# Hybrid decoder layer on eight cores: the memory-query weights get a landing place of their own, the stick-breaking values are summed by channel halves, a maximum moves ahead of a split, and weight products move ahead of score products

## Chip, cores and metric

One Trainium2 chip, all 8 cores, one launch. The metric is device time in microseconds, which is that of the slowest core. Times below are microseconds unless marked ns, counted from the start of the profiled span.

## What is computed

One layer: one input projection of x (2048 tokens, 1024 channels), three mixers on its columns, and an output projection with a layer norm.

```
proj = x @ w_in          # gq gk gv gg ga | sq sk sv sg | mq mg
o_gla = gated linear attention, chunks of 64, decay from log_sigmoid(ga @ w_a2 + b_a) / 16
o_sb  = stick-breaking attention: w[t,s] = sigmoid(z[t,s]) * prod_{s<j<t} sigmoid(-z[t,j]),  z = sq.sk / 8
o_mem = softmax(mq @ km^T / 8) @ vm,   km, vm = mem @ w_mem_kv     # 256 memory tokens, 4 heads
y = concat(o_gla*silu(gg), o_sb*silu(sg), o_mem*silu(mg)) @ w_out
out = LayerNorm(ALPHA * x + y)
```

## The kernel before, in words

**Tiling.** Each core owns 256 tokens (two tiles of 128) and walks back over the seven groups of 256 tokens before them (`NPRE` = 7; group j is used in the units n = 4j to 4j+3, one for each of the four stick-breaking heads). Every fp32 product is made in three passes of fp32r words: a value is rounded to a high word (ScalarE, `round_item`, L290, or L368 for x), the rest is the low word (VectorE, `split_item`, L416, or L503 for x), and TensorE takes hi*hi, hi*lo and lo*hi (`three_passes`).

**The opening stage, `project_own`.** TensorE makes ten units in a fixed order, `UNITS` = gk, ga, gq, mq, sq, gv0, km, vm, sv, sk (`run`, L553 on). Each is 48 matmuls of 128x256 (ga: 16), and takes turns on two PSUM banks, `v_ps` for the even ones and `kt_ps` for the odd ones; so gq is the `v_ps` of L608 and mq the `kt_ps` of L608 behind it, sv the `v_ps` of L598. A unit waits until its weights are split (`split_done`) and until its bank has been taken by VectorE or ScalarE. Smaller work is put between the halves of a unit by `work_before`: the decay logits (L616) in the middle of gq, the memory scores of tile 0 (`scores(0)`, L628) in the middle of sv, and in sk the turned probabilities (`turn_probs`, L635), the level products of the linear attention (`level_bank`, L658), `keys_queries` (L668), `turn_keys` (L676), `scores(1)` and `memory_output` (L646).

**Loads.** SyncE's queue issues all loads of this stage. First, without a wait: four quarters of x with gk's weights (L221), ga, the small decay weights, and gq in two halves. The rest follows `LOADS`; the n-th entry goes to slot n modulo 3 (`x_raw` 0, `x_raw` 1, `third_raw`) and waits until what lay in the slot three entries before has been split (L226 to L234). mq is the fourth entry (slot 0, behind the split of all x quarters), sq the fifth, gv0 the sixth, then mem, km, vm, wvka0, wvka1 (the two channel halves of the weights of sv, gk and ga for the earlier groups), wk and next (x of the first earlier group).

**VectorE's order** is a written-out list. Around the change: split gq1, add the bias to the decay logits (L513, waits for L616), split mq (L416), and the decay sums; later split wvka1, `multiply(0)`, `maxima(0)`, split wk, `overlay(0, 0, 2)`, `multiply(1)`, `same_token` (L543), the rest of `overlay(0, ...)`, split next, `maxima(1)`, `overlay(1, 0, 4)`, `take_memory(0)`, the rest of `overlay(1, ...)`, `take_memory(1)`. `maxima(s)` is one reduce over the scores (L444) and a tiny scaling (L447); ScalarE's exponentials of that tile (`exps`, L339) wait for it, `turn_probs(s)` waits for those, and ScalarE's `copy_probs(s)` (L347) and TensorE's `memory_output(s)` follow. `overlay` (L490, L485) copies level products into the attention matrix; `level_bank` reuses a PSUM bank once it has been overlaid.

**The second stage, `stick_prefix`.** Its blocks follow on every engine. TensorE starts with `products(1)`, 144 matmuls of the first earlier group (24 values, 48 keys, 24 gla, 24 values, 24 gla), of which `first[1]` = 24 come ahead of `scores(0)` and `scores(1)` (L1192, L1193; they need the own keys split and copied, L1005 and L1009). Then, for each unit n: `scores(n + 2)`, a part of the todo list, `turn(n)` (L1203, waits for `w_done`, VectorE's L1042), the other part, `weighted_sum(n - 1)`. `scores(n)` for n of 2 or more waits until ScalarE's two sigmoids of unit n - 2 are done (L879, L880, `sig_done`). GpSimd clears `k_lo`, `low_0` and `low_t` (L840 to L843) as soon as `scores(1)` of the memory part is done (`keys_free`). VectorE's `split_x` (L1000) releases the products of the next group, and `split_keys` (L1005, behind ScalarE's L889) the next group's scores.

Of the kernel before, what the change touches and what calls it, by code (L numbers as in the profile page):

```python
# [65 lines left out]
def project_own(nc, ins, ident, later, x_hi, x_lo, x_raw, wk, wvka, q_both, gate, gv, qs, att, kd, end_decay, mem_out, o_sb, state, scratch, units_ps, k_ps, block, sems):  # L66
# [20 lines left out]
    dram |= {"gv0": ins["w_gv"][0]} | {f"wvka{n}": ins["w_vka"][n] for n in range(2)}  # L87
    LOADS = ["x", "gk", "gq", *ITEMS[ITEMS.index("mq"):]]
    RS = 3
    NB = 2  # L90
    with ExitStack() as ctx:
# [16 lines left out]
        of_half = sb("of_half", [P, 2])  # L108
        same_token = third_raw[:, 0:TILES * W].rearrange("p (s c) -> p s c", s=TILES)
        gsum = logit  # L110
# [7 lines left out]
        probs = spare[:, 0:TILES * MEM_H * N_MEM].rearrange("p (s h m) -> p s h m", s=TILES, h=MEM_H)  # L118
        probsT = spare[:, TILES * MEM_H * N_MEM:][:, 0:MEM_H * MB * P].rearrange("p (j t) -> p j t", t=P)
        bank = ctx.enter_context(nc.psum_tensor("own_bank", [P, 5, BANK], F32))  # L120
        logit_ps, kq_ps = k_ps[:, :], k_ps[:, :]
# [5 lines left out]
        x_loaded, x_rounded, x_split = [sem(f"own_x_loaded{q}") for q in range(XQ)], sem("own_x_rounded"), sem("own_x_split")  # L127
        ga_loaded, dec_loaded, gq0_loaded = sem("ga_loaded"), sem("dec_loaded"), sem("gq0_loaded")
        loaded = [sem(f"own_loaded{s}") for s in range(RS)]
# [48 lines left out]
        def parts(name):  # L178

            if name == "ga":  # L180
                view = places(name)[0][:, 0:KC * P].rearrange("p (k c) -> p k c", c=P)
                return ga_raw[:, 0:KC * RANK].rearrange("p (k c) -> p k c", c=RANK), view[:, :, 0:RANK], view[:, :, RANK:2 * RANK]
            if name[:-1] in PIECES:
                unit_, n = name[:-1], int(name[-1])
                size = 2 * D // PIECES[unit_]
                raw = quarter_raw(n)[:, D // 2:] if unit_ == "gk" else raw_of(LOADS.index(unit_))[:, n * size:(n + 1) * size]
                return [raw, *(words[:, n * size:(n + 1) * size] for words in places(unit_))]
            raw = raw_of(LOADS.index(name))
            if name in ("mem", "next"):
                return raw[:, 0:2 * D], *(flat(x[:, MEM if name == "mem" else 1]) for x in (x_hi, x_lo))  # L190
            if name.startswith("wvka"):
                n = int(name[4:])
                return raw, *(flat(w[:, n * KC // 2:(n + 1) * KC // 2, :]) for w in wvka)
            return raw[:, 0:2 * D], *places(name)
# [23 lines left out]
        @block.sync  # L218
        def _(sp):
            for q in range(XQ):  # L220
                sp.dma_start(quarter_raw(q), ins["x_gk"][q]).then_inc(x_loaded[q], 16)  # L221
            sp.dma_start(ga_raw[:, :], ins["w_ga"]).then_inc(ga_loaded, 16)
            sp.dma_start(w2[:, :], ins["w_alpha2"]).then_inc(dec_loaded, 16)
            for n in range(2):
                sp.dma_start(parts(f"gq{n}")[0], dram[f"gq{n}"]).then_inc(loaded[2] if n else gq0_loaded, 16)
            for n, name in list(enumerate(LOADS))[RS:]:  # L226
                if n == RS:
                    sp.wait_ge(x_split, XQ)
                    sp.wait_ge(*split_done(f"gk{XQ - 1}"))
                elif LOADS[n - RS] == "gq":  # L230
                    sp.wait_ge(*split_done("gq1"))
                elif LOADS[n - RS] != "gk":
                    sp.wait_ge(*split_done(LOADS[n - RS]))
                sp.dma_start(raw_of(n)[:, 0:dram[name].shape[-1]], dram[name]).then_inc(loaded[n % RS], 16)  # L234
# [37 lines left out]
        def _(act):  # L272
            load_table(nc, EXP_LN_SET)

            def round_item(name):
                if name == "ga":
                    act.wait_ge(pads_set, 1)
                    act.wait_ge(ga_loaded, 16)
                elif name[:-1] == "gk":
                    act.wait_ge(x_loaded[int(name[-1])], 16)  # L280
                elif name == "gq0":
                    act.wait_ge(gq0_loaded, 16)
                else:
                    n = LOADS.index("gq" if name == "gq1" else name)

                    act.wait_ge(loaded[n % RS], (n // RS + (n % RS == 2)) * 16)
# [125 lines left out]
        def _(dve):  # L412
# [96 lines left out]
            split_item("gq1")  # L509
            dve.wait_ge(ga_loaded, 16)  # L510
            dve.wait_ge(logit_ready, 1)
# [31 lines left out]
            nc.vector.tensor_tensor(same_token, qk[:, :, 0:W], qk[:, :, W:2 * W], ALU.mult).then_inc(same_done, 1)  # L543
            overlay(0, 2, NL + 1)
            split_item("next")
            maxima(1)
            overlay(1, 0, 4)
# [5 lines left out]
        def _(pe):  # L553
            def run(name, *between):
# [8 lines left out]
                u = unit_at[name]  # L563
                for item in {"gk": (), "gq": ("gq0",), "km": ("mem", "km"), "sv": ("wvka0", "wvka1"), "sk": ("wk",)}.get(name, (name,)):
                    pe.wait_ge(*split_done(item))
# [13 lines left out]
                elif name == "gk":  # L579
                    for q in range(XQ):  # L580
                        pe.wait_ge(x_split, q + 1)
                        pe.wait_ge(*split_done(f"gk{q}"))
                        for a, n in ((a, n) for a in range(2) for n in range(KC // XQ)):
                            k, at_ = q * KC // XQ + n, (q * 2 + a) * KC // XQ + n
                            ws = (w[:, at_ * P:(at_ + 1) * P] for w in (whi, wlo))
                            for i, (w, x) in enumerate(three_passes(*ws, x_hi[:, at, k], x_lo[:, at, k])):
                                last = nc.tensor.matmul(acc[:, a * OWN:(a + 1) * OWN], w, x, start=(k == 0 and a == 0 and i == 0),
                                                        stop=(k == KC - 1 and a == 1 and i == 2), skip_group_check=True)
                elif name in ("vm", "gv0", "sv"):
                    for i in range(2):  # L590
                        for k in range(KC):
                            work_before(i, k)
                            if name == "sv":
                                ws = (w[:, k, 0:HW] for w in wvka)
                            else:
                                ws = (w[:, k * 2 * P:(k + 1) * 2 * P] for w in (whi, wlo))
                            for n, (w, x) in enumerate(three_passes(*ws, x_hi[:, at, k], x_lo[:, at, k])):
# [14 lines left out]
            def logits():  # L612
                pe.wait_ge(dec_loaded, 16)
                pe.wait_ge(*taken("ga"))
# [84 lines left out]
def stick_prefix(nc, ins, x_hi, x_lo, x_raw, wk, wvka, q_both, v_ps, kt_ps, ident, k_all, ga_all, o_sb, gate, w2_raw, w2, low_0, low_t, k_ps, block, sems, own):  # L699
# [13 lines left out]
    with ExitStack() as ctx:  # L713
# [101 lines left out]
        def _(sp):  # L815
            for n in range(1, NPRE + NG + 2):

                if n <= RS:
                    sp.wait_ge(*own["split_done"](("wvka1", "next")[n - 1]))
                elif n < NPRE + RS:  # L820
                    sp.wait_ge(x_split, QUARTERS * (n - RS))
                else:
                    sp.wait_ge(gw_split, n - NPRE - RS + 1)
# [39 lines left out]
        def _(act):  # L863
# [28 lines left out]
            def round_values(j):  # L892
                act.wait_ge(*((v_ready, j) if j else (own["acc_ready"], own["unit_at"]["sv"] + 1)))
                if j == 0:
                    act.wait_ge(own["m_done"], TILES)
                    act.wait_ge(own["kq_ready"], 1)
                    act.wait_ge(*own["split_done"]("wk"))
                if j >= 2:
# [224 lines left out]
        def _(pe):  # L1123
# [113 lines left out]
            todo = products(1)  # L1237
            first = [0, KC * 3, *(len(todo) - KC * 5 // 2 * (SB_H - 1 - n) for n in range(SB_H))]
            pe.wait_ge(*own["split_done"]("next"))
# [4 lines left out]
            for n in range(NUNIT):  # L1244
# [7 lines left out]
                else:  # L1252
                    todo = gate_products(h)
                half = len(todo) // 2 if n else len(todo) - KC * 3
                if n + 2 < NUNIT:
# [7 lines left out]
                if n == NUNIT - 2:  # L1263
                    turn_low(1)
                run(todo, 0, half)
                if n == NUNIT - 2:
# [808 lines left out]
```

## Time and profile before

| | |
|---|---|
| median of 3 runs | 377.33 us (377.33 to 377.59) |
| the profiled execution | 377.6 us |
| its span on the slowest core (core 2) | 375.9 us |
| spans of the eight cores | 373.5 to 375.9 us |
| busy on core 2: TensorE / VectorE / ScalarE / GpSimd | 354.3 / 278.3 / 217.6 / 28.5 us |
| TensorE's granted clock, by core | 0.994 to 0.996 |

The span runs from the first to the last instruction of one core; the execution's own time is 1.7 us more. The timeline shows each instruction with its start and length, and in brackets the idle time of its engine just before it and who ended it. Matmuls are pipelined: one of 256 columns is drawn 0.28 us long, and they start 0.12 us apart, so a drawn end lies 0.16 us past the moment at which the next could have started.

### The profile page before, as it was taken

Reading aid. Unit: us, or ns where it says so; the run is one execution under the profiler, and the core shown is the slowest. Engines: PE = TensorE matmul, PEld = TensorE weight load, DVE = VectorE, ACT = ScalarE, POOL = GpSimd, SP = SyncE. Lnnn points to the kernel's source line nnn. Section 1 sums busy time; section 2 is a strip of 40 time slices with the busy share of each in tenths; the row PEclk is TensorE's granted clock in tenths of the full one; section 3 lists DMA queues with packets and bytes.
Section 4 is the critical chain, followed back from the end, with each engine's and each line's share of the span. In section 5 each row is a group of like instructions: output and inputs, shape, how many; then the busy total and the mean of one; then the engine's idle time right before and its main releaser. Section 6 shows DMA issues by size and latency. Waiting matters only on the chain.

```text
span 375.9 us, 7033 instructions; the slowest of 8 cores (373.5 to 375.9 us)
## 1 busy us (share of the span) xinstructions
PE 354.3 (94%) x2824; PEld 345.1 (92%) x2824; DVE 278.3 (74%) x498; ACT 217.6 (58%) x391; POOL 28.5 (8%) x48
## 2 busy tenths in 40 slices
PE   1989989998999999999999999999999999999991
PEld 1889989988999999999999999999999999998881
DVE  2768988965797777676785865967877678787856
ACT  3567699673565445455445546446677887766401
POOL 8500000211200000000000000000120000100002
PEclk9999999999999999999999999999999999999998
DMA  6888862030002030200303003333235699900002
GB/s 188 220 276 266 295 229 112 2 124 2 2 14 100 2 112 2 87 26 2 112 2 112 3 2 112 113 113 112 95 132 158 224 316 317 317 15 2 0 0 112
DMA packets 6961, 41.61 MB, mean 111 GB/s; under 512 B 897, under 2 KB 1170, under 8 KB 2578
## 3 DMA queue, kind: packets, MB, share of 16 engines
q1 hardware_dynamic: 6498, 40.13, 32.2%
q10 hardware_dynamic: 432, 1.05, 0.7%
q8 instruction: 22, 0.36, 0.4%
q14 instruction: 9, 0.07, 0.1%
HBM read 40.13 MB, written 1.05 MB: 110 GB/s over the span
## 4 chain that ended last, share of the span: by engine, by line
PE 71%; DVE 12%; ACT 7%; DMA 6%; issue 3%; SPq 0%; DVEq 0%; ACTq 0%
PE kt_ps L1177 14%; PE v_ps L1177 12%; PE mt L1605 10%; PE k_ps L1177 9%; PE mix_bank L1933 6%; PE ob L1215 3%; PE tb L1203 3%; DMA x_raw<-in_x_gk 2%; DMA x_raw<-in_w_own 2%; DMA x_raw<-in_w_vka 2%; PE kt_ps L608 2%; DVE x_lo L416 2%; PE zs L1192 2%; PE cum L1591 2%; PE zs L1193 2%
## 5 line engine op out<-in xcount | busy, mean ns | idle before, releaser
L879 ACT ACTIVATE beta<-zs 128x512 f32<-128x512 f32 x32 | 19.1, 598 | 54.1 <-PE zs L1193 50.0
L1049 DVE TENSOR_TENSOR wT_lo<-tb,wT_hi 128x512 fp32r<-128x512 f32 (+2 forms) x36 | 21.8, 616 | 32.1 <-ACT wT_hi L913 31.8
L1035 DVE TENSOR_TENSOR_SCAN prod<-keep,carry 128x256 f32<-128x256 f32 x56 | 38.9, 736 | 0.0
L913 ACT ACTIVATE wT_hi<-tb 128x512 fp32r<-128x512 f32 (+2 forms) x36 | 19.0, 540 | 30.8 <-PE tb L1203 30.7
L1177 PE MATMUL k_ps<-wvka_hi,x_hi 128*128 128x272 f32 x112 | 33.3, 297 | 0.0
L1177 PE MATMUL kt_ps<-x_hi,wk_hi 128*128 128x256 f32 x112 | 32.3, 288 | 0.2 <-DVE x_lo L1000 0.2
L1605 PE MATMUL mt<-kd_hi,x_hi 128*128 128x256 f32 x112 | 31.9, 285 | 0.6 <-DVE kd_lo L1484 0.6
L1177 PE MATMUL k_ps<-wvka_lo,x_hi 128*128 128x272 f32 x112 | 32.4, 290 | 0.0
L1177 PE MATMUL k_ps<-wvka_hi,x_lo 128*128 128x272 f32 x112 | 32.3, 288 | 0.0
L1177 PE MATMUL v_ps<-wvka_hi,x_hi 128*128 128x256 f32 x112 | 32.1, 287 | 0.1
L1177 PE MATMUL kt_ps<-x_hi,wk_lo 128*128 128x256 f32 x112 | 31.7, 283 | 0.0
L1177 PE MATMUL kt_ps<-x_lo,wk_hi 128*128 128x256 f32 x112 | 31.7, 283 | 0.0
L1605 PE MATMUL mt<-kd_hi,x_lo 128*128 128x256 f32 x112 | 31.7, 283 | 0.0
L1605 PE MATMUL mt<-kd_lo,x_hi 128*128 128x256 f32 x112 | 31.7, 283 | 0.0
L1177 PE MATMUL v_ps<-wvka_hi,x_lo 128*128 128x256 f32 x112 | 31.5, 281 | 0.0
L1177 PE MATMUL v_ps<-wvka_lo,x_hi 128*128 128x256 f32 x112 | 31.4, 281 | 0.0
L1605 PEld LDWEIGHTS mt<-kd_hi,x_hi 128*128 128x128 f32 x112 | 21.4, 191 | 0.9 <-issue 0.9
L1177 PEld LDWEIGHTS kt_ps<-x_hi,wk_hi 128*128 128x128 f32 x112 | 21.4, 191 | 0.4 <-DVE x_lo L1000 0.4
L1042 DVE TENSOR_TENSOR prod<-beta,prod 128x512 f32<-128x512 f32 (+2 forms) x36 | 21.7, 612 | 0.0
L1605 PEld LDWEIGHTS mt<-kd_lo,x_hi 128*128 128x128 f32 x112 | 21.4, 191 | 0.0
L1605 PEld LDWEIGHTS mt<-kd_hi,x_lo 128*128 128x128 f32 x112 | 21.4, 191 | 0.0
L1177 PEld LDWEIGHTS v_ps<-wvka_hi,x_hi 128*128 128x128 f32 x112 | 21.2, 189 | 0.3 <-issue 0.3
(351 smaller groups left out, 1228.0 us busy)
## 6 DMA issues: line engine op xcount, KB each, us to landing
x_raw<-in_xT SPq DMA_DIRECT2D x7, 1024.0 KB, 5.2
x_raw<-in_x_pre SPq DMA_DIRECT2D x7, 1024.0 KB, 7.6
x_raw<-in_w_gate SPq DMA_DIRECT2D x4, 1024.0 KB, 4.9
wo_raw<-in_w_out SPq DMA_DIRECT2D x4, 1024.0 KB, 10.6
x_raw<-in_w_vka SPq DMA_DIRECT2D x2, 1056.0 KB, 7.7
x_raw<-in_x_gk SPq DMA_DIRECT2D x4, 512.0 KB, 7.8
x_raw<-in_w_own SPq DMA_DIRECT2D x2, 1024.0 KB, 9.9
third_raw<-in_w_own SPq DMA_DIRECT2D x2, 512.0 KB, 10.8
```

Source lines behind the costliest of these rows:

```text
L416: nc.vector.tensor_tensor(lo, raw, hi.bitcast(F32), ALU.subtract).then_inc(split, 1)
L608: last = nc.tensor.matmul(acc[:, a * OWN:(a + 1) * OWN], w, x, start=(k == 0 and n == 0), stop=(k == KC - 1 and n == 2))
L879: nc.scalar.activation(beta[:, s], z, ACT.Sigmoid, scale=SCALE)
L913: last = nc.scalar.activation(wT_words(0, n)[:, i, first:], turned_words()[:, i, first:], ACT.Copy)
L1035: last = nc.vector.tensor_tensor_scan(prod[:, s, t, 0:seen(j, t)][:, ::-1], k, k, 1.0 if j == 0 else before[:, t, :], ALU.mult, ALU.bypass)
L1042: last = nc.vector.tensor_tensor(prod[:, s, tiles, 1:keys + 1], beta[:, ring, tiles, 0:keys], prod[:, s, tiles, 1:keys + 1], ALU.mult)
L1049: last = nc.vector.tensor_tensor(wT_words(1, n)[:, i, first:], turned_words()[:, i, first:], wT_words(0, n)[:, i, first:].bitcast(F32), AL ...
L1177: last = nc.tensor.matmul(out, a, b, start=start, stop=stop)
L1203: last = nc.tensor.transpose(tb[:, at:at + P], prod[:, n % PROD, t, 1 + i * P:1 + (i + 1) * P], ident[:])
L1215: last = nc.tensor.matmul(ob[:, h, first:], v_both[:, j % 2, i, h, :, :].rearrange("p b d -> p (b d)"), wT_words(part, n)[:, i, first:], s ...
L1605: last = nc.tensor.matmul(mt[:, k, :], x, kd, start=(p == 0 and i == 1 and k % 2 == 0 and n == 0), stop=(p == NPRE - 1 and i == 1 and k % ...
L1933: last = nc.tensor.matmul(y_ps(s, c), g, w, start=(n == 0 and i == 0), stop=(n == KC - 1 and i == 2))
```

## The change

- **Loads.** mq leaves the three slots: it lands in `spare` (a part of `k_all`, unused until the memory probabilities are written there), and its load is issued right behind gq's halves, without a wait, with a semaphore of its own. All later entries move up one slot: sq takes the place in the queue that mq had, gv0 no longer waits for the split of gq1, and mem waits for that of gq1 and no longer for that of mq. next lands in `third_raw`, so `same_token` moves to `spare`. In `stick_prefix` the loads of groups 2 and 3 wait for the splits of wk and wvka1 (before: wvka1 and next), and ScalarE's `round_values(0)` for that of next (before: wk).
- **Semaphores.** `ga_loaded` and `dec_loaded` become one, so ga's users wait for the small decay weights too.
- **sv.** The unit is summed by channel halves: for each half of the channels both tiles, the wait for wvka1 between the halves.
- **VectorE.** `maxima(1)` comes ahead of split next.
- **Filler.** 30 matmuls of `products(1)` come ahead of `scores(0)` (before: 24), and in unit 0 eight of the rest ahead of `scores(2)`; `turn(0)` still follows 60 of the 144.

```diff
-    LOADS = ["x", "gk", "gq", *ITEMS[ITEMS.index("mq"):]]
+    LOADS = ["x", "gk", "gq", *ITEMS[ITEMS.index("sq"):]]
...
-        same_token = third_raw[:, 0:TILES * W].rearrange("p (s c) -> p s c", s=TILES)
+        same_token = spare[:, TILES * MEM_H * N_MEM + MEM_H * MB * P:][:, 0:TILES * W].rearrange("p (s c) -> p s c", s=TILES)
...
-            raw = raw_of(LOADS.index(name))
+            raw = spare if name == "mq" else raw_of(LOADS.index(name))
...
-            sp.dma_start(ga_raw[:, :], ins["w_ga"]).then_inc(ga_loaded, 16)
-            sp.dma_start(w2[:, :], ins["w_alpha2"]).then_inc(dec_loaded, 16)
+            sp.dma_start(ga_raw[:, :], ins["w_ga"]).then_inc(ga_dec_loaded, 16)
+            sp.dma_start(w2[:, :], ins["w_alpha2"]).then_inc(ga_dec_loaded, 16)
             for n in range(2):
                 sp.dma_start(parts(f"gq{n}")[0], dram[f"gq{n}"]).then_inc(loaded[2] if n else gq0_loaded, 16)
+            sp.dma_start(parts("mq")[0], dram["mq"]).then_inc(mq_loaded, 16)
...
             overlay(0, 2, NL + 1)
+            maxima(1)
             split_item("next")
-            maxima(1)
             overlay(1, 0, 4)
...
+                elif name == "sv":
+                    for half in range(2):
+                        pe.wait_ge(*split_done(f"wvka{half}"))
+                        for i in range(2):
+                            work_before(half, i * KC // 2)
+                            for k in range(half * KC // 2, (half + 1) * KC // 2):
+                                ws = (w[:, k, 0:HW] for w in wvka)
+                                for n, (w, x) in enumerate(three_passes(*ws, x_hi[:, at, k], x_lo[:, at, k])):
+                                    last = nc.tensor.matmul(acc[:, i * 2 * P:(i + 1) * 2 * P], x[:, i * P:(i + 1) * P], w,
+                                                            start=(k == 0 and i == 0 and n == 0),
+                                                            stop=(k == KC - 1 and i == 1 and n == 2), skip_group_check=True)
...
-                    sp.wait_ge(*own["split_done"](("wvka1", "next")[n - 1]))
+                    sp.wait_ge(*own["split_done"](("wk", "wvka1")[n - 1]))
...
-                    act.wait_ge(*own["split_done"]("wk"))
+                    act.wait_ge(*own["split_done"]("next"))
...
-            first = [0, KC * 3, *(len(todo) - KC * 5 // 2 * (SB_H - 1 - n) for n in range(SB_H))]
+            first = [0, KC * 15 // 4, *(len(todo) - KC * 5 // 2 * (SB_H - 1 - n) for n in range(SB_H))]
...
-                half = len(todo) // 2 if n else len(todo) - KC * 3
+                half, ahead = len(todo) // 2 if n else len(todo) - KC * 3, 0 if n else KC
+                run(todo, 0, ahead)
                 if n + 2 < NUNIT:
                     scores(n + 2)
...
-                run(todo, 0, half)
+                run(todo, ahead, half)
```

## Rows read from the trace of the kernel before

**Rows 1.** The page: each engine's busy time, share of the span, instructions.
```profile
PE 354.3 (94%) x2824; PEld 345.1 (92%) x2824; DVE 278.3 (74%) x498; ACT 217.6 (58%) x391; POOL 28.5 (8%) x48
```

**Rows 2.** Spans of the cores (span, mean granted clock).
```profile
core 5: 373.5 us, clock 0.996
...
core 7: 374.7 us, clock 0.996
```

**Rows 3.** Timeline, TensorE, core 2, 24 to 96 us (start, length, operation [idle before]).
```profile
24.65 0.28 PE L608 MATMUL v_ps<-x_hi,wvka_lo 128*128 128x256 f32 x1
26.02 0.39 PE L608 MATMUL kt_ps<-x_hi 128*128 128x256 f32 x1 [1.09 <-DVE x_lo L416]
...
56.17 0.35 PE L598 MATMUL v_ps<-wvka_hi,x_hi 128*128 128x256 f32 x1 [1.09 <-DVE wvka_lo L416]
...
78.66 1.09 PE L635 MATMUL own_bank<-ident,k_all 128*128 128x128 f32 x8 [0.75 <-ACT k_all L339]
...
80.82 0.61 PE L658 MATMUL own_bank<-gate,fac 128*128 128x128 f32 x4
...
81.54 2.00 PE L646 MATMUL own_bank<-state,k_all 128*128 128x64 f32 x16
...
88.67 0.35 PE L1192 MATMUL zs<-k_both,q_both 128*128 128x256 f32 x1 [0.52 <-issue]
...
90.56 0.39 PE L1192 MATMUL zs<-k_both,q_both 128*128 128x256 f32 x1 [0.70 <-ACT keep L880]
...
95.45 0.49 PE L1203 MATMUL tb<-ident,prod 128*128 128x128 f32 x3
```

**Rows 4.** Timeline, TensorE, core 5: the first matmul of mq's unit.
```profile
24.93 0.39 PE L608 MATMUL kt_ps<-x_hi 128*128 128x256 f32 x1 [0.18 <-DVE x_lo L416]
```

**Rows 5.** Timeline, TensorE, core 7: the same matmul.
```profile
26.00 0.39 PE L608 MATMUL kt_ps<-x_hi 128*128 128x256 f32 x1 [0.44 <-DVE x_lo L416]
```

**Rows 6.** Timeline, ScalarE, core 2: rounding of gq1, mq and sq.
```profile
15.81 1.06 ACT L290 ACTIVATE wvka_hi<-third_raw 128x1024 fp32r<-128x1024 f32 x1 [0.18 <-DMA third_raw<-in_w_own]
21.73 1.92 ACT L290 ACTIVATE x_hi<-x_raw 128x2048 fp32r<-128x2048 f32 x1 [4.85 <-DMA x_raw<-in_w_own]
...
26.10 1.91 ACT L290 ACTIVATE wvka_hi<-x_raw 128x2048 fp32r<-128x2048 f32 x1 [0.61 <-DMA x_raw<-in_w_own]
```

**Rows 7.** Timeline, VectorE, core 2: the splits of mq and of wvka1.
```profile
23.68 2.29 DVE L416 TENSOR_TENSOR x_lo<-x_raw,x_hi 128x2048 fp32r<-128x2048 f32 x1 [0.81 <-ACT x_hi L290]
...
53.71 2.36 DVE L416 TENSOR_TENSOR wvka_lo<-x_raw,wvka_hi 128x2112 fp32r<-128x2112 f32 x1 [0.75 <-ACT wvka_hi L290]
```

**Rows 8.** Timeline, VectorE, core 7: the split of mq.
```profile
23.66 2.29 DVE L416 TENSOR_TENSOR x_lo<-x_raw,x_hi 128x2048 fp32r<-128x2048 f32 x1 [0.17 <-ACT x_hi L290]
```

**Rows 9.** Timeline, TensorE, core 2: the last unit, for the spacing (chain of waits, merged).
```profile
271.14 5.77 PE v_ps L1177 x48
```

**Rows 10.** Timeline, VectorE, core 2: scaling of tile 0, maxima of tile 1, an overlay.
```profile
61.98 0.17 DVE L447 TENSOR_SCALAR top<-top 128x4 f32<-128x4 f32 x1
...
74.46 1.21 DVE L444 TENSOR_REDUCE top<-own_bank 128x4 f32<-128x1024 f32 x1
75.71 0.93 DVE L447 TENSOR_SCALAR top<-top 128x4 f32<-128x4 f32 x1
...
78.01 0.90 DVE L490 COPY_PREDICATED att<-level_mask,own_bank 128x256 f32<-128x256 int32 x2 [0.87 <-PE own_bank L658]
```

**Rows 11.** Timeline, GpSimd, core 2: its memsets.
```profile
72.98 1.95 POOL L840 MEMSET k_lo<- 64x1024 f32 x2 [57.65 <-PE own_bank L628]
...
75.45 1.17 POOL L843 MEMSET low_words<- 113x1280 f32 x1
```

**Rows 12.** Timeline, ScalarE, core 2: the first exponential of tile 1.
```profile
76.67 0.47 ACT L339 ACTIVATE k_all<-own_bank,top 128x256 f32<-128x256 f32 x1 [2.32 <-DVE top L447]
```

**Rows 13.** Timeline, VectorE, core 2: weights of unit 0, keys of the first earlier group.
```profile
93.16 0.62 DVE L1042 TENSOR_TENSOR prod<-beta,prod 128x128 f32<-128x128 f32 x2
...
98.63 1.39 DVE L1005 TENSOR_TENSOR k_lo<-kt_ps,k_both 64x512 fp32r<-64x512 f32 x2 [1.45 <-ACT k_both L889]
```

More of the change, by code:

```diff
@@ L127, in project_own @@
         x_loaded, x_rounded, x_split = [sem(f"own_x_loaded{q}") for q in range(XQ)], sem("own_x_rounded"), sem("own_x_split")
-        ga_loaded, dec_loaded, gq0_loaded = sem("ga_loaded"), sem("dec_loaded"), sem("gq0_loaded")
+        ga_dec_loaded, gq0_loaded, mq_loaded = sem("ga_dec_loaded"), sem("gq0_loaded"), sem("mq_loaded")
         loaded = [sem(f"own_loaded{s}") for s in range(RS)]
@@ L277, in round_item @@
                     act.wait_ge(pads_set, 1)
-                    act.wait_ge(ga_loaded, 16)
+                    act.wait_ge(ga_dec_loaded, 32)
                 elif name[:-1] == "gk":
@@ L282, in round_item @@
                     act.wait_ge(gq0_loaded, 16)
+                elif name == "mq":
+                    act.wait_ge(mq_loaded, 16)
                 else:
@@ L509, in _ @@
             split_item("gq1")
-            dve.wait_ge(ga_loaded, 16)
+            dve.wait_ge(ga_dec_loaded, 32)
             dve.wait_ge(logit_ready, 1)
@@ L563, in run @@
                 u = unit_at[name]
-                for item in {"gk": (), "gq": ("gq0",), "km": ("mem", "km"), "sv": ("wvka0", "wvka1"), "sk": ("wk",)}.get(name, (name,)):
+                for item in {"gk": (), "gq": ("gq0",), "km": ("mem", "km"), "sv": (), "sk": ("wk",)}.get(name, (name,)):
                     pe.wait_ge(*split_done(item))
@@ L588, in run @@
                                                         stop=(k == KC - 1 and a == 1 and i == 2), skip_group_check=True)
-                elif name in ("vm", "gv0", "sv"):
+                elif name == "sv":
[9 more added lines that the diff above has]
+                                                            stop=(k == KC - 1 and i == 1 and n == 2), skip_group_check=True)
+                elif name in ("vm", "gv0"):
                     for i in range(2):
@@ L592, in run @@
                             work_before(i, k)
[L593 to L596, printed above, removed]
+                            ws = (w[:, k * 2 * P:(k + 1) * 2 * P] for w in (whi, wlo))
                             for n, (w, x) in enumerate(three_passes(*ws, x_hi[:, at, k], x_lo[:, at, k])):
@@ L612, in logits @@
             def logits():
-                pe.wait_ge(dec_loaded, 16)
+                pe.wait_ge(ga_dec_loaded, 32)
                 pe.wait_ge(*taken("ga"))
```

## Prediction, made before the changed kernel was built or run

> **What bounds the kernel now.** I read the page first: TensorE is busy for 354.3 of 375.9 us [rows 1], so a gain can only be idle time of TensorE that goes away, or work taken from it. The change takes no matmul away: 48 in sv as before, 144 in the first earlier group as before. So the second view is the timeline of TensorE on the slowest core, core 2, where the reader should look at the brackets [rows 3]. Between 24 and 91 us there are five large ones, and the change has an edit for each: 1.09 ahead of mq's unit, 1.09 ahead of sv, 0.75 ahead of `turn_probs(1)`, 0.52 ahead of `scores(0)`, 0.70 ahead of `scores(2)`. A bracket counts from the drawn end of the matmul before; matmuls start 5.77 / 48 = 0.12 apart [rows 9] and are drawn 0.28 long [rows 3], so the next could have started 0.16 earlier, and each stall is worth its bracket plus 0.16.
>
> The third view is the other cores [rows 2], since the time is that of the slowest. Core 5 starts mq's unit at 24.93 and ends at 373.5: 348.6 from there on [rows 2, 4]. Core 7 starts it at 26.00 and ends at 374.7: 348.7 [rows 2, 5]. Core 2 starts it at 26.02 and ends at 375.9: 349.9, which is 348.6 and the 1.25 of sv's stall [rows 3]. So the cores differ by when mq's unit starts and whether sv waits, and by nothing else that matters. Core 5 already is what the first two edits aim at: its mq unit waits 0.18 and its end shows no loss at sv.
>
> **mq's early load.** On core 2 the chain ahead of mq's unit is: load landed, rounding on ScalarE at 21.73 after 4.85 idle [rows 6], split on VectorE at 23.68 after 0.81 idle [rows 7], TensorE at 26.02. Rounding of gq1, the load just ahead, starts at 15.81 [rows 6]; mq comes 5.92 later since its load was issued only when x had been split. sq, queued directly behind mq, is rounded 4.37 after it [rows 6]. With mq queued directly behind gq1, I take the same 4.37: rounding at 20.2. The ends are 21.73, as now, and anything earlier; earlier than 20.9 is worth nothing, for VectorE comes to mq's split only when the bias of the decay logits is added, at 23.68 - 0.81 = 22.87 [rows 7], and rounding to split takes 23.68 - 21.73 = 1.95. From split to TensorE it is 26.02 - 23.68 = 2.34, so the unit starts at 22.87 + 2.34 = 25.21: a gain of 0.81, not of 1.25. On core 7 the split waits only 0.17 [rows 8], so the same edit gains 0.17 there; its unit starts at 25.83.
>
> In SyncE's queue sq takes mq's place behind the same wait, gv0 and mem are issued earlier, and all land behind mq in order; none gates TensorE now. The loads of the second and third earlier groups change their waits, and their words are used tens of microseconds later: nothing. ga waits for the small decay weights too; they are the next load of the same queue and are ahead of gq's halves, for which ScalarE then waits anyway: nothing, and if that cover were gone the price is bounded by the same wait for gq.
>
> **sv by halves.** TensorE could start sv at 56.17 - 1.25 = 54.92, less 0.81, so 54.11. Its first half needs wvka0 alone. wvka1's split ends at 53.71 + 2.36 = 56.07 [rows 7], and 24 matmuls take 24 x 0.12 = 2.88, to 56.99: even if ScalarE and VectorE came no earlier, the second half does not wait. Gain 1.25 on core 2; on cores 5 and 7, by the constant 348.6, about nothing. TensorE is then 2.06 ahead of the trace on core 2; that what follows keeps up, core 5 shows, which runs at that pace already.
>
> **maxima(1) ahead of split next.** `scores(1)` is done at 72.98, the moment GpSimd's memsets start on it [rows 11]. VectorE is then free, having finished tile 0's overlays. The reduce takes 1.21 [rows 10], so the scaling starts at about 74.22. Alone it takes 0.17 [rows 10]. In the trace of before the second one took 0.93, from 75.71 to 76.64 [rows 10], and GpSimd's last memset ended at 76.62 [rows 11]: it was held until then. Now it meets the k_lo memsets, which end at 72.98 + 1.95 = 74.93. So the scaling ends between 74.4 and 74.95; I take 74.95. The exponentials, at 76.67 now [rows 12], start then, and `turn_probs(1)` follows 78.66 - 76.67 = 1.99 later, at 77.0. TensorE comes to it at 78.66 - 0.91 = 77.75, so the whole 0.91 is gained, with 0.75 to spare. The Trainium skill, page SBUF — State Buffer, section Who interferes with whom, says that GpSimd and a VectorE operation in a two-port mode exclude each other, and that the second to issue is blocked for one whole instruction of the other. By that the scaling is let in after the second k_lo memset and the 0.91 stands; the trace of before can't tell it from a hold through the whole series, because the memset that it met there was the last.
>
> Queued behind `maxima(1)` is split next, now from 74.95 to 77.24 (2.29, by the same size in [rows 7]), then two overlays in 0.90 [rows 10], to 78.14. The level products that wait for those come to TensorE after `turn_probs(1)`, at 77.75 + 1.09 = 78.84 [rows 3]: covered by 0.7. With the probabilities copied earlier, `memory_output(1)` needn't wait either: it starts at 81.54, the products before it are drawn to 80.82 + 0.61 = 81.43 [rows 3], so 0.11 + 0.16 = 0.27 more.
>
> **Filler.** `scores(0)` gets its keys for 88.67; TensorE was free at 88.67 - 0.68 = 87.99. Six more matmuls take it to 88.71, 0.04 past the need. Eight ahead of `scores(2)` take that from its free slot, 90.56 - 0.86 = 89.70, to 90.70, 0.14 past its need of 90.56. Then 22 matmuls instead of 36 stand ahead of `turn(0)`: 95.45 - 90.56 - 14 x 0.12 = 3.21, so `turn(0)` comes at 93.91 instead of 95.45 [rows 3]. Its input is ready at 93.16 + 0.62 = 93.78 plus the 0.04 [rows 13]. It fits, barely; gain 1.54. All later parts keep their order: the keys of the first earlier group end 12 matmuls behind `turn(0)`, as before.
>
> **The sum.** Core 2: 0.81 + 1.25 + 0.91 + 0.27 + 1.54 = 4.78, so 371.1. Core 7: 0.17 + 0.91 + 0.27 + 1.54 = 2.89, so 371.8. The slowest core changes: core 7 sets the end, and the time falls by 375.9 - 371.8 = 4.1, not by 4.78. The profiled execution took 377.6; 377.6 - 4.1 = 373.5. The median of the runs, 377.33, lies 0.27 below the profiled execution, so I forecast 373.2.
>
> **Rivals.**
> - GpSimd holds the scaling through all its memsets, to 76.64 as in the trace of before. Then the exponentials start where they do now, 0.91 and 0.27 are lost, and the time is 373.2 + 1.18 = 374.4. For it: the 0.93 of [rows 10]. Against it: the memsets are four instructions. I give it 0.12.
> - The filler's 1.54 is given back. From the first earlier group's keys on, VectorE runs a dense chain (split keys, split x, weights), and the products of the next group wait for the last split of x. If that chain started no earlier, TensorE would wait there: 373.2 + 1.54 = 374.7. Against it: the chain's start at 98.63 waited 1.45 for ScalarE's words of those keys [rows 13], so it moves with TensorE. 0.12.
> - mq lands no earlier (21.73 again). Core 2 then loses 0.81 and stands at 371.9, core 7 loses 0.17: 373.4. It would hardly show in the time, only in the row. 0.04.
> - The other side: mq's 1 MB does not stay behind the quarters of x, gk and gq but takes turns with them on the same DMA engines, so that the first units start late. Its place is the first 12 us; its price is at most one such load, 4.37 to 5.92 [rows 6]. Core 7 would end at 376.2 to 377.7, the median at 377.6 to 379.1. It decides from a delay of 4.1 on. Against it: gq1, mq and sq, queued together or in turn, land one after the other [rows 6]. 0.04.
> - The edits remove stalls that other work fills at once, no change: 0.02.
>
> **How the numbers follow.** The forecast holds 0.66: 373.2, by itself 372.3 to 373.9 (core 2's 371.1 as the slowest, or the mq and scaling terms a little short). The range reaches up to the two cases that lose a term: 372.3 to 374.9. A measurement of this kernel can tell about 0.2% (0.75 us) from no change; every case but the last two is faster by more: faster 0.94, same 0.02, slower 0.04.
>
> **What would show it.** In the timeline of TensorE: mq's unit at 25.2 to 25.8 on every core with a bracket near 0.2, ended by VectorE's split directly behind L513; no bracket ahead of sv's first or second half, `turn_probs(1)`, `scores(0)` or `scores(2)`; `turn(0)` behind `w_done` by 0 to 0.2. In VectorE's: L447 of tile 1 no longer than 0.8. In the view of cores: spans closer together than the 2.4 of now, and another core slowest. A bracket of over 0.5 ahead of `turn_probs(1)` would show the first rival, one of over 0.5 at the first matmul of the second earlier group's products the second. A first split of x that starts later than now would show the last, and the forecast wrong.

## The result, and the profile after

The change is faster, by less than forecast: median 374.85 us of five runs against 377.54 of the kernel before, ratio 0.9924, 95% interval 0.9898 to 0.9951. In a later set it measured 0.9916 (0.9893 to 0.9939). Forecast was 373.2, a ratio of 0.989; the range 372.3 to 374.9 is 0.987 to 0.994, so the result lies just inside its upper end. (A sixth run took 413 with the clock of one die at 0.82 to 0.86; runs like it are left out of the ratios, and of the medians here and below.) The profiled execution took 376.07, with a span of 374.4 on core 7.

First the view of the cores (span, mean granted clock), three of eight:

```profile
core 0: 371.9 us, clock 0.996
...
core 6: 371.1 us, clock 0.994
core 7: 374.4 us, clock 0.992
```

The forecast had core 7 as the slowest at 371.8, and in this execution it is the slowest, but at 374.4 (in the other four runs it is core 3 or 4). Where the 2.6 are is seen in its timeline of TensorE, the places of [rows 3] and [rows 5] one after the other (start, length, operation [idle before]):

```profile
19.99 0.36 PE L619 MATMUL v_ps<-x_hi,wvka_hi 128*128 128x256 f32 x1 [1.99 <-DVE qk L439]
...
28.89 0.39 PE L619 MATMUL kt_ps<-x_hi 128*128 128x256 f32 x1 [0.18 <-DVE x_lo L419]
...
57.78 0.28 PE L600 MATMUL v_ps<-wvka_hi,x_hi 128*128 128x256 f32 x1
...
79.29 1.04 PE L646 MATMUL own_bank<-ident,k_all 128*128 128x128 f32 x8
...
81.50 0.59 PE L657 MATMUL own_bank<-state,k_all 128*128 128x64 f32 x4
...
85.36 0.36 PE L1188 MATMUL v_ps<-wvka_hi,x_hi 128*128 128x256 f32 x1 [0.44 <-DVE v_both L1025]
...
88.98 0.28 PE L1203 MATMUL zs<-k_both,q_both 128*128 128x256 f32 x1
...
90.90 0.29 PE L1203 MATMUL zs<-k_both,q_both 128*128 128x256 f32 x1
...
94.08 0.55 PE L1214 MATMUL tb<-ident,prod 128*128 128x128 f32 x3
```

Nearly all is as forecast from the second row down: 0.18 ahead of mq's unit, no bracket ahead of sv, `turn_probs(1)`, `memory_output(1)`, `scores(0)`, `scores(2)` and `turn(0)`. From mq's unit to the end it is 374.4 - 28.89 = 345.5; the forecast's 371.8 - 25.83 is 346.0. But the unit starts at 28.89 where it was to start at 25.83, and two brackets are new. The first is the 1.99 ahead of gq's unit, which was no item of the prediction at all. (VectorE's L439 is named, the copy of gk's result; it stands behind the split of gq0 on VectorE, so what came late is gq0.) The second is the 0.44 ahead of `products(1)`.

ScalarE of the same core shows when gq0, gq1 and mq arrived; the first line is gq0 in the kernel before:

```profile
15.02 1.06 ACT L290 ACTIVATE wvka_hi<-third_raw 128x1024 fp32r<-128x1024 f32 x1 [2.12 <-DMA third_raw<-in_w_own]
```
```profile
16.86 1.06 ACT L293 ACTIVATE wvka_hi<-third_raw 128x1024 fp32r<-128x1024 f32 x1 [3.35 <-DMA third_raw<-in_w_own]
18.12 1.06 ACT L293 ACTIVATE wvka_hi<-third_raw 128x1024 fp32r<-128x1024 f32 x1 [0.20 <-DMA third_raw<-in_w_own]
20.60 1.91 ACT L293 ACTIVATE x_hi<-k_all 128x2048 fp32r<-128x2048 f32 x1 [1.42 <-DMA k_all<-in_w_own]
```

gq0 is 1.84 later than before, and mq follows gq1 by only 2.48, not 4.37. The three loads still land in the order of issue, but part of mq's bytes moved before gq0 was complete. The bytes show it. On core 7 before, up to gq0's landing, and after, up to gq0's landing (stretch, busy time of the engines, granted clock, DMA share, GB/s):

```profile
0.00:15.00 15.00, 6.47 (x36) 6.50 (x37) 5.84 (x14) 6.08 (x10) 13.00 (x29) 1.00 0.78 214
```
```profile
0.00:16.80 16.80, 9.52 (x56) 9.46 (x57) 5.81 (x14) 6.19 (x10) 13.36 (x30) 1.00 0.86 237
```

214 GB/s for 15.0 us are 3.2 MB, 237 for 16.8 are 4.0 MB. The same loads had been issued ahead of gq0; 0.8 MB more were moved before it was complete.

The trace also keeps the single packets, and they tell the loads apart: gq's are of 4096 bytes (a row of a 128x1024 half), mq's of 8192 (a row of 128x2048). When gq0 was complete on core 7, 79 of mq's 128 packets had ended, 0.65 MB. On the other cores it was 21 (core 6, where gq0 landed first, at 15.02) to 60; in the kernel before, where mq is issued at 13.7, it was none on this core. And a load raises its semaphore in 16 steps, of which its users wait for the last. gq0's first step is no later than before (13.03 against 13.59 on core 7), its last is at 16.84 and not 15.00, and mq's first, at 17.07, lies behind it, as on every core. So the early load didn't hold up gq0 as a whole: it moved while some parts of gq0 were done and others were not, and those others came late.

The second part of the delay is the clock. Core 7, behind its 1.99 of idle, and core 0, behind 2.03:

```profile
20.00:22.00 2.00, 2.00 (x10) 2.00 (x11) 1.29 (x2) 1.40 (x1) 0.00 (x0) 0.57 0.93 295
22.00:24.00 2.00, 2.00 (x13) 2.00 (x12) 0.00 (x0) 0.51 (x1) 0.00 (x0) 0.58 1.02 258
```
```profile
20.00:22.00 2.00, 2.00 (x18) 1.87 (x16) 0.17 (x1) 1.37 (x1) 0.00 (x0) 1.00 0.99 299
```
```profile
18.86 0.36 PE L619 MATMUL v_ps<-x_hi,wvka_hi 128*128 128x256 f32 x1 [2.03 <-DVE qk L439]
...
26.27 0.39 PE L619 MATMUL kt_ps<-x_hi 128*128 128x256 f32 x1 [0.18 <-DVE x_lo L419]
```

On core 7 (two lines) the granted clock is 0.57 and 0.58 in these stretches, on core 0 (third line) it stays at 1.00. gq's unit and what stands in it take 28.89 - 19.99 = 8.90 on core 7 and 26.27 - 18.86 = 7.41 on core 0: a fall to the lower of the two levels (1.2 of 2.4 GHz) cost 1.49 there. It fell on three of the eight cores (2, 4 and 7).

Last the move of `maxima(1)`: VectorE and GpSimd of core 7, to be read beside [rows 10, 11]:

```profile
74.50 1.23 DVE L447 TENSOR_REDUCE top<-own_bank 128x4 f32<-128x1024 f32 x1 [0.56 <-PE own_bank L639]
75.76 0.74 DVE L450 TENSOR_SCALAR top<-top 128x4 f32<-128x4 f32 x1
75.83 2.29 DVE L419 TENSOR_TENSOR x_lo<-third_raw,x_hi 128x2048 fp32r<-128x2048 f32 x1
...
84.53 0.68 DVE L1025 TENSOR_TENSOR v_both<-v_ps,v_both 128x512 fp32r<-128x512 f32 x1
```
```profile
74.52 1.95 POOL L851 MEMSET k_lo<- 64x1024 f32 x2 [59.17 <-PE own_bank L639]
76.53 0.53 POOL L853 MEMSET low<- 113x512 f32 x1
```

The scaling ended at 75.76 + 0.74 = 76.50; the two memsets of k_lo ended at 74.52 + 1.95 = 76.47, and two more followed them. So it was let in between two instructions of GpSimd. The Trainium skill, page SBUF — State Buffer, section Who interferes with whom, has it that whoever issues first holds the shared ports for its whole instruction, and that the other is blocked. Here the trace agrees, with 0.74 against 0.17 alone [rows 10], and shows that the hold ends with one instruction and not with the series.

### The profile page after: what moved, and what is told of

Read it like the earlier page. It is cut to its first block, busy times and chain, and to the rows that moved or that the text cites. A ratio compares the mean times of both kernels' runs of the same rounds, so it can differ in the third digit from the quotient of the medians.

```text
span 374.4 us, 7034 instructions; the slowest of 8 cores (371.1 to 374.4 us)
## 1 busy us (share of the span) xinstructions
PE 355.7 (95%) x2824; PEld 347.8 (93%) x2824; DVE 277.4 (74%) x498; ACT 217.6 (58%) x391; POOL 28.5 (8%) x48
## 4 chain that ended last, share of the span: by engine, by line
PE 82%; DVE 9%; DMA 3%; ACT 2%; issue 2%; SPq 1%; DVEq 0%; ACTq 0%
PE kt_ps L1188 14%; PE v_ps L1188 12%; PE mt L1617 10%; PE k_ps L1188 9%; PE mix_bank L1945 6%; PE v_ps L619 4%; DMA third_raw<-in_w_own 3%; PE ob L1226 3%; PE tb L1214 3%; PE kt_ps L609 3%; PE kt_ps L619 3%; PE cum L1603 2%; PE zs L1203 2%; PE zs L1204 2%; PE own_bank L669 2%
```

## The experiments

**What the early load does.** Theory 1: mq, issued fourth, shares the DMA engines with gq's halves; gq0 is late, TensorE idles ahead of gq, and on some cores its clock falls. Rivals: gq is late for another reason, or the early load is a gain and the other edits are not. Four kernels, on one chip.

`mq_after_x`: the changed kernel with one line more.

```diff
+            sp.wait_ge(x_loaded[XQ - 1], 16)
             sp.dma_start(parts("mq")[0], dram["mq"]).then_inc(mq_loaded, 16)
```

> The changed kernel, with one wait more: the load of mq is issued only when the last quarter of x has landed (about 11 to 12 us instead of 5.5). Theory 1 (mq's bytes, queued early, take turns with gq's two halves, gq0 lands 1 to 2 us later, TensorE idles ahead of gq and in some cores its clock falls): gq0 is back at 14.4 to 15.3, the bracket ahead of gq is under 0.9, mq's unit starts at 24.9 to 25.8 on every core, the part from there to the end is 345.5 to 346.1 as in the changed kernel, and the time is 372.7 to 373.7, about 1 to 2 us below the changed kernel. Theory 2 (gq is late for another reason, such as the place where mq lands or the merged semaphore): gq0 stays at 15.5 to 16.8 and the time at 374.3 to 376.2.

Measured: 373.41, ratio 0.9923 (0.9908 to 0.9938). The time is as theory 1 has it, but the ratio, to the kernel before of the same chip, is that of the change (0.9924): times don't tell the two apart, rows do. They are as expected only in part: gq0 landed at 14.0 to 15.9 by core, five brackets ahead of gq are over the 0.9 that theory 1 allowed, mq's unit started at 24.6 to 27.1, and core 1 still shows the stall:

```profile
19.07 0.36 PE L620 MATMUL v_ps<-x_hi,wvka_hi 128*128 128x256 f32 x1 [1.98 <-DVE qk L440]
```

When x's last quarter has landed, gq's halves are still under way, so issuing mq then is still too early. The clock fell on no core, in spite of the 1.98. (The 27.1, on core 6, is not gq's: gq0 landed at 14.8 there, and TensorE had waited 1.20 in gk's unit for a late quarter of x and gk.)

`mq_after_gq0`: the same line with `gq0_loaded`.

> The changed kernel, with the load of mq issued only when gq's first half has landed (about 15 us). Theory 1: gq0 at 14.4 to 15.0, gq1 at most 0.3 later than before, mq lands at 20.5 to 22, its unit starts at 25.0 to 26.5 by core, sv does not wait on any core, time 373.0 to 374.2. Theory 2: as the changed kernel, 374.3 to 376.2.

Measured: 373.62, ratio 0.9925 (0.9911 to 0.9939); gq0 at 13.9 to 14.8, mq's unit at 24.5 to 25.9, no wait ahead of sv on any core, as theory 1 expected (mq's unit somewhat earlier). mq still lands in its new place and the merged semaphore is still there, so neither made gq late. With gq back in time, mq itself is now late on some cores (1.3 ahead of its unit on core 5).

`early_mq_alone`: the loads, slots and semaphores of the change on the kernel before, nothing else.

> Only the loads of the change (mq in its own place, issued fourth, the other loads moved up); sv by tiles, maxima behind split next and the filler as before. Theory 1: gq0 lands at 15.0 to 16.8, mq's unit starts at 25.6 to 28.9 by core, the part from there to the end stays at 348.6, so the slowest core ends at 375 to 377.5 and the time is 376.5 to 379: from 1 us faster to 1.5 slower than before. If an early mq is a gain by itself, as the prediction's sum had it: 376.0 to 376.6, with every core's mq unit at 24.9 to 25.8.

Measured: 377.84, ratio 1.0031 (1.0015 to 1.0048): slower than before, inside what theory 1 allowed. gq0 at 12.9 to 16.3, mq's unit at 24.3 to 26.9 (25.5 as a mean, and 25.6 in the trace of before, so in this one execution the rows don't show the loss), and from there to the end 348.6 to 349.3. Cores 0, 1 and 3 wait 1.4 to 2.2 ahead of gq, and three cores (0, 3, 4) wait 0.46 to 0.77 ahead of sv again. Core 1, with the longest wait:

```profile
18.48 0.36 PE L611 MATMUL v_ps<-x_hi,wvka_hi 128*128 128x256 f32 x1 [2.20 <-DVE qk L439]
```

`others_no_mq`: the kernel before with sv by halves, `maxima(1)` moved and the filler; its loads untouched.

> The change without its loads: sv by halves, maxima(1) ahead of split next, and the filler, with the loads and slots of before. Theory 1: gq0 at 14.4 to 15.0 as before, mq's unit at 24.9 to 26.3 by core, no wait at sv, the part from there to the end 345.5 to 346.1, slowest core 371.2 to 372.2, time 372.9 to 373.9: faster than the whole change. If the early mq is what the gain rests on: slower than the whole change, 375.5 or more.

Measured: 373.25, ratio 0.9915 (0.9901 to 0.9929), time and rows as theory 1 expected or up to 0.7 earlier: gq0 at 13.7 to 14.6, mq's unit at 24.4 to 25.7, to the end 345.5 to 345.6. This alone gives at least what the whole change gives. Core 7 of it, the same two matmuls as at the top:

```profile
16.97 0.36 PE L616 MATMUL v_ps<-x_hi,wvka_hi 128*128 128x256 f32 x1 [0.66 <-DVE qk L436]
...
24.36 0.39 PE L616 MATMUL kt_ps<-x_hi 128*128 128x256 f32 x1 [0.18 <-DVE x_lo L416]
```

**What each of the other edits is worth.** `others_no_mq` with one edit undone at a time; since start-up noise moves mq's unit by a microsecond or two between cores and executions (it starts at 27.95 on core 3 of no_halves and at 27.70 on core 4 of no_filler, where x came late without an early mq), the stretch from there to the end tells more than the time.

`no_halves`:

```diff
-                elif name == "sv":
-                    for half in range(2):
...
-                elif name in ("vm", "gv0"):
+                elif name in ("vm", "gv0", "sv"):
```

> The kernel others_no_mq (the change without its loads) with sv by tiles again. Theory (the halves pay only on cores whose wvka1 is split late, through late loads): the cores whose mq unit starts by 25.0 end as in others_no_mq, 345.5 to 345.8 after it; those where it starts at 25.3 or later wait 0.5 to 1.1 ahead of sv. Slowest core 371.5 to 372.5, ratio 0.992 to 0.996 to the kernel before, that is 0.2 to 1.2 us slower than others_no_mq. Rival (the halves save the same on every core): all cores at 346.5 or more.

Measured: 374.27, ratio 0.9924 (0.9908 to 0.9939). Every core lost something, 0.15 to 1.0, so the sizes are as the theory has them and the rule for which core isn't: core 2, whose mq unit started early, at 24.67, waited the longest.

```profile
PE v_ps L598 <- DVE wvka_lo L416: 0.9, 1, 0.9
```

`no_maxima`:

```diff
-            maxima(1)
             split_item("next")
+            maxima(1)
```

> others_no_mq with maxima(1) behind split next again. By the prediction's terms 0.91 + 0.27 = 1.18 comes back; the new wait of 0.44 for VectorE's split of the own values should shrink in exchange, but the slack of 0.41 that scores(0) has behind its keys goes first: the part from mq's unit to the end 346.3 to 346.8, ratio 0.9935 to 0.9955. Rival (the hold by GpSimd's memsets makes the move worthless): within 0.2 of others_no_mq.

Measured: 374.19, ratio 0.9936 (0.9915 to 0.9958). To the end it is 346.7 to 346.9, 1.25 more than in others_no_mq, at the upper end of what was expected; the wait ahead of `turn_probs(1)` is back whole, and the rival (a hold that makes the move worthless) falls.

```profile
PE own_bank L643 <- ACT k_all L339: 0.8, 1, 0.8
```

`no_filler`:

```diff
-            first = [0, KC * 15 // 4, *(len(todo) - KC * 5 // 2 * (SB_H - 1 - n) for n in range(SB_H))]
+            first = [0, KC * 3, *(len(todo) - KC * 5 // 2 * (SB_H - 1 - n) for n in range(SB_H))]
...
-                half, ahead = len(todo) // 2 if n else len(todo) - KC * 3, 0 if n else KC
-                run(todo, 0, ahead)
+                half = len(todo) // 2 if n else len(todo) - KC * 3
```

> others_no_mq with 24 matmuls ahead of scores(0) and none ahead of scores(2). By the prediction's term 1.54 comes back: the part from mq's unit to the end 346.9 to 347.2, brackets of 0.1 to 0.6 ahead of scores(0) and 0.70 ahead of scores(2), ratio 0.995 to 0.9965. Rival (the gain is given back at the next group's products, which wait for the split of x): within 0.2 of others_no_mq.

Measured: 374.19, ratio 0.9943 (0.9923 to 0.9964). To the end it is 346.6 to 346.8, 1.15 more: not 1.54, less than the expected 346.9 to 347.2, and not given back either. Its waits on core 0 show why:

```profile
PE zs L1200 <- ACT keep L888: 0.7, 1, 0.7
PE v_ps L1185 <- DVE v_both L1022: 0.4, 1, 0.4
```

0.70 ahead of `scores(2)` is back, with its 0.16 that is 0.86. Ahead of `scores(0)` only 0.29 is: it starts 59.66 behind mq's unit, 0.43 earlier than with six matmuls more (0.72) ahead of it. The 0.44 that `products(1)` now waits for VectorE have eaten the rest of that room; 0.86 and 0.29 are the 1.15.

`values_first` tests this: `others_no_mq` with VectorE's last `take_memory` behind `split_values(0)`.

```diff
             overlay(1, 4, NL + 1)
-            take_memory(1)
+            late_take.append(lambda: take_memory(1))
...
             split_values(0)
+            own["late_take"][0]()
             split_keys(0)
```

> others_no_mq with one VectorE step moved: the last take_memory goes behind the split of the own values, for which the products of the first earlier group wait 0.44 in the changed kernel. Theory: the step is 0.6 long, so that wait goes; scores(0) has 0.41 of slack behind its keys, so TensorE gains 0.4: the part from mq's unit to the end 345.1 to 345.2, ratio 0.990 to 0.991. Rival: scores(0) or turn(0) waits for VectorE by as much, and nothing changes.

Measured: 372.79, ratio 0.9898 (0.9881 to 0.9915). To the end it is 345.1 to 345.2, as expected, and of the waits of TensorE between 30 and 112 us on its slowest core one is left:

```profile
PE kt_ps L1188 <- DVE x_lo L1010: 0.2, 1, 0.2
```

The stretches from the first matmul of mq's unit, in us, on cores of each profile without a stall at sv or a fall of the clock in between (`scores` and `turn` are those of `stick_prefix`):

| kernel | sv | turn_probs(1) | memory_output(1) | scores(0) | turn(0) | end |
|---|---|---|---|---|---|---|
| before | 29.04 | 51.54 | 54.42 | 61.55 | 68.34 | 348.6 |
| the change | 28.90 | 50.40 | 52.61 | 60.09 | 65.19 | 345.5 |
| others_no_mq | 28.90 | 50.40 | 52.62 | 60.09 | 65.20 | 345.5 |
| no_maxima | 28.90 | 51.31 | 54.20 | 61.38 | 66.49 | 346.8 |
| no_filler | 28.89 | 50.39 | 52.61 | 59.66 | 66.44 | 346.7 |
| values_first | 28.89 | 50.40 | 52.62 | 59.67 | 64.85 | 345.2 |

**The change once more, the dose, and the mended version**, on one chip.

> The changed kernel once more, on the same chip as the three that follow. Theory (mq queued early delays gq's halves): gq0 lands at 15.0 to 16.9, brackets of 0.7 to 2.3 ahead of gq, on some cores TensorE's granted clock at its lower level just behind; the slowest core 372 to 374.5, ratio 0.990 to 0.995.

Measured: 373.92, ratio 0.9916 (0.9893 to 0.9939). gq0 at 14.5 to 15.8, brackets ahead of gq of 0.31 to 1.79, mq's unit at 25.1 to 26.4, slowest span 371.8. All of these lie lower than expected, if only in part, and the clock fell on no core, against the expectation; on core 7 of the first profile the fall alone was 1.49 of the 2.6 between the slowest spans, 374.4 and 371.8.

> others_no_mq once more, on the same chip as change_again. Theory: below change_again by 0.5 to 2.0 us. Rival (the early load is worth nothing either way): within 0.3 us of it.

Measured: 372.93, ratio 0.9904 (0.9874 to 0.9934). mq's unit starts at 24.4 to 25.6, 0.78 earlier than in change_again as a mean over the cores (25.03 against 25.81), and the slowest span is 371.1 against 371.8. The medians differ by 0.99, as expected, but the intervals of the ratios overlap. The spans of all cores in all runs decide it, since their mean varies less than the slowest one. It is 371.3 in change_again (371.0 to 371.5 by run) and 370.7 in others_again (370.5 to 370.9); in the first set of the change it was 372.2. On the chip of the first four kernels it is 374.8 in early_mq_alone and 374.0 in the kernel before. So the early load costs about 0.7 as a mean over the cores, with the other edits or without them. Issued behind x's last quarter it still costs some (mq_after_x 371.0), behind gq0 nothing (mq_after_gq0 370.7, others_no_mq 370.7).

`half_mq_early`:

```diff
-            sp.dma_start(parts("mq")[0], dram["mq"]).then_inc(mq_loaded, 16)
+            sp.dma_start(parts("mq")[0][:, 0:D], dram["mq"][:, 0:D]).then_inc(mq_loaded, 16)
+            sp.wait_ge(gq0_loaded, 16)
+            sp.dma_start(parts("mq")[0][:, D:2 * D], dram["mq"][:, D:2 * D]).then_inc(mq_loaded, 16)
```

> The changed kernel with the load of mq in two halves: the first issued fourth, as in the change, the second when gq's first half has landed. Dose of the suspected cause: theory says that gq0 lands about half as late as in change_again against 14.4 (14.7 to 15.7), brackets ahead of gq of 0.3 to 1.3, time between change_again and the kernel that issues all of mq behind gq0: 373.3 to 374.5 on the scale of a kernel before of 376.9. Rival (any early extra load delays gq0 alike, whatever its size): as change_again.

Measured: 374.36, ratio 0.9930 (0.9902 to 0.9958). gq0 landed at 14.5 to 15.2, between the two, as the dose has it (as a mean 14.83; 14.28 in others_again, 15.25 in change_again); the brackets ahead of gq reach 1.71. The time is no better than the change's, because now mq's second half is late too: four cores wait 1.1 to 2.0 ahead of mq's unit. Core 6, with its clock just behind:

```profile
27.07 0.38 PE L621 MATMUL kt_ps<-x_hi 128*128 128x256 f32 x1 [1.95 <-DVE x_lo L421]
```
```profile
29.00:31.00 2.00, 2.00 (x12) 2.00 (x11) 2.00 (x2) 2.00 (x4) 0.00 (x0) 0.50 0.13 53
```

There and on core 4 (1.80 idle) the granted clock fell to 0.50, and sv came 30.4 behind mq's unit and not 28.9: 1.5 again. Behind the 1.70 of core 3 it stayed up.

`gq0_and_values` joins `mq_after_gq0` and `values_first`.

> Two mends together: all of mq issued when gq's first half has landed (in its own place, as the change has it), and VectorE's last take_memory behind the split of the own values. Theory: mq's unit at 24.5 to 25.9 and 345.1 to 345.2 from there to the end, ratio 0.989 to 0.991, the fastest of the four.

Measured: 372.95, ratio 0.9902 (0.9875 to 0.9929), mq's unit at 24.4 to 26.1, 345.1 to 345.3 to the end: as expected in its rows and in its ratio. It has the lowest ratio of its four, by little. With `values_first` (0.9898) it is the fastest of this study, both ahead of the change in the estimate (0.9916 and 0.9924); the intervals overlap, but the mean spans don't (370.2 to 370.8 by run, and 371.0 to 371.5 in change_again).

## Why the prediction was right, and where it was not

- **TensorE's stalls are what the change is worth, and the slowest core decides.** Right: busy time stayed (354.3 and 355.7). That core 7 was the slowest is luck: it was so by its late gq0 and its clock, and in the other runs it is another core. The starts of mq's unit, which the forecast took as fixed by core, change with every execution.
- **maxima(1) and memory_output(1), 0.91 + 0.27.** The mechanism is right and the size somewhat low: by the table, without sv's 0.14, `turn_probs(1)` came forward by 1.00 and `memory_output(1)` by 1.67, where 0.91 and 1.18 were forecast. By no_maxima it is 1.25. The scaling took 0.74 up to the end of the first pair of memsets, as forecast.
- **sv by halves, 1.25 on core 2, nothing on cores 5 and 7.** The mechanism is right, and it isn't nothing elsewhere: 0.15 to 1.0 by no_halves, and 0.14 in the table where sv had no stall before.
- **Filler, 1.54.** Mis-sized: 1.15. The step that failed is "TensorE was free at 87.99": pulling the work before `products(1)` forward by 1.67 made TensorE arrive ahead of `split_values(0)`, so 0.44 became a new wait, and the room ahead of `scores(0)` shrank from 0.68 to 0.29. The prediction asked what VectorE owed to `turn_probs(1)` and `memory_output(1)`, and not what it owed to the next unit. values_first gives 0.4 of it back.
- **mq's early load, 0.81 on core 2 and 0.17 on core 7.** Wrong in sign. The step that failed is "With mq queued directly behind gq1, I take the same 4.37", with "all land behind mq in order; none gates TensorE now": it priced what mq does to its own landing, and nothing that it does to the loads ahead. mq did land early enough, VectorE's L513 was the limit as said, and the 0.18 stood on every core; but gq0 came up to 1.8 later and L513 with it. The rival on the other side named this mechanism, with x as its place, a delay of 4.1 as the point where it decides and a late first split of x as its sign; it had 0.04. What was held against it, that gq1, mq and sq land one after the other, is so in every trace and doesn't speak against it: loads that land in order can still share the time. Its place was gq, its size up to 1.8, and on three cores a fall of the clock added 1.5. x was not late: on core 7 gk's unit started at 7.28, and at 8.53 before. The trace of before held the sign: on core 7, 3.2 MB had been moved when gq0 landed, and the quarters of x with gk's weights, the decay weights and gq0 are 2.7 MB, so nearly all of gq1 (0.5 MB) had moved ahead of gq0's end there already. The Trainium skill, page DMA: Bandwidth & Descriptors, section Queues, rings and completion order, says that completion is not first in, first out per issuing engine. No run here shows that of whole loads (gq0, gq1 and mq complete in the order of issue on every core); the traces show the weaker thing, that 0.65 MB of a later load can move before an earlier one is complete.
- **The sum.** 3.1 less than 348.6 behind mq's unit, where 2.7 was forecast, and 3.1 more ahead of it than forecast on the profiled core 7. The edits share what they gain: undone one at a time, `maxima(1)` and the filler cost 1.25 and 1.15, with sv's 0.14 that is 2.54 of the 3.1. The forecast of the likeliest case came out 1.3 us too low by the ratio. That the result is still inside the range is luck: its upper end was set by two rivals that did not come true (a hold through all memsets, a filler given back whole), and the loss came from a third that it did not cover.

Left open: whether mq's bytes overtake gq's within one DMA engine, or move on engines that are done with gq while others still carry it. The steps of the semaphores fit the second (on core 7 gq1's first step follows gq0's by 1.24 and its last gq0's last by 1.26, and none of mq's comes before gq0 is complete), but the trace doesn't name a packet's engine, so it is not shown. Why an idle of 1.99 on one core is followed by the lower clock and one of 2.03 on another isn't, stays open too.

## What to carry to other kernels

A load that is issued early "behind" others on the same queue isn't free for them: price the loads that TensorE waits for next, by comparing the bytes moved at their landing with the bytes that had to come first. Split a span at one well-chosen instruction and compare the two parts by core: here it separated a gain of 3.1 us from a loss of up to 3.1 that the total showed as one small number. The mean of all cores' spans tells kernels apart that the slowest core doesn't. And where several stalls are pulled out of one stretch, look for the next instruction of each other engine that TensorE will now reach too early.

## What the runs showed of the hardware

- A stall of TensorE can cost twice: behind an idle of 1.99 us on core 7 the granted clock was 0.57 and 0.58 over the next two stretches of 2 us, and the unit took 1.49 us longer than on core 0, whose clock stayed at 1.00 behind 2.03 us of idle. Two cores of half_mq_early show the same 1.5 us.
- Loads on one queue landed in the order of issue and still shared their time: on core 7 of the change 79 of mq's 128 packets had ended when gq0, issued two loads earlier, was complete. gq0 landed at 13.7 to 14.6 with mq issued late (others_no_mq), at 14.5 to 15.2 with half of mq (0.5 MB) issued behind gq1 (half_mq_early), and at 14.5 to 15.8 and 15.0 to 16.8 with the whole of it (change_again and the change).
